# A state update moved away from the linear output it shares its accumulator banks with

### What is the reference?

```python
# attention, per 128-token block: meta keys + previous block + own block
s = jnp.einsum('...tkgd,...skd->...kgts', q, k) * (HEAD_DIM ** -0.5)
p = jax.nn.softmax(jnp.concatenate([jnp.where(mask, s, NEG_INF), sink], axis=-1), axis=-1)[..., :-1]
o_attn = jnp.einsum('...kgts,...skd->...tkgd', p.astype(v.dtype), v)
# recurrence, per chunk and head
q_d = q * jnp.exp(b); k_d = k * jnp.exp(-b); k_end = k * jnp.exp(b_last - b)   # b = cumsum(log_f)
scores = jnp.where(causal, jnp.einsum('bnthd,bnshd->bnhts', q_d, k_d), 0.0)
o_intra = jnp.einsum('bnhts,bnshv->bnthv', scores, v)
chunk_state = jnp.einsum('bnshd,bnshv->bnhdv', k_end, v)
S_next = jnp.exp(b_last)[..., None] * S + chunk_state
o_inter = jnp.einsum('bnthd,bnhdv->bnthv', q_d, S)
o_hg = rms_norm(o_intra + o_inter, norm_g) * jax.nn.silu(hg)
merged = jax.nn.sigmoid(ga) * o_attn + jax.nn.sigmoid(gb) * o_hg
```

### What was edited?

The entries of each block are put into `back` in another order. Before, `hgo` and `hgu` of a block were one entry. After, in passes 1, 3 and 4, `hgo` is one entry, the attention item that used to follow the pair is the next, and `hgu` is an entry of its own behind it, directly ahead of the next block's `hga`. As a dense product goes ahead of every entry, `hgo` and `hgu` now have two dense products and one attention item between them. Pass 2 (`SSTATE`) keeps the pair. Nothing else changes: the products, the sizes, the banks and the waits are the same.

```diff
-        heads = [s for m in range(4) for s in ([("hga", m)], [("hgo", m), ("hgu", m)])]
         rest = back[8:] + [[("av",) + items[-1]]]
-        back = back[:8] + [s for pair in zip(heads, rest) for s in pair] + rest[len(heads):]
+        back = back[:8]
+        for m in range(4):
+            heads = [("hgo", m), ("hgu", m)]
+            back += [[("hga", m)], rest.pop(0)] + ([heads, rest.pop(0)] if st == SSTATE else [heads[0:1], rest.pop(0), heads[1:2]])
+        back += rest
```

### What does the profiler show before the change?

The page is one execution under the profiler, slowest core; times in us unless marked ns, Lnnn a source line. Parts: engine busy times, 40 slices in busy tenths (PEclk is TensorE's granted clock), DMA queues, the critical chain, the costliest instruction groups (busy, mean ns, idle before and its releaser), DMA issues.

```text
span 1425.7 us, 26980 instructions; the slowest of 8 cores (1414.6 to 1425.7 us)
## 1 busy us (share of the span) xinstructions
PE 1260.2 (88%) x8436; PEld 629.2 (44%) x8436; DVE 949.3 (67%) x1913; ACT 730.3 (51%) x1286; POOL 218.1 (15%) x277
## 2 busy tenths in 40 slices
PE   3878879988999998789998999979999987976996
PEld 1544434444444444344443444434554443433442
DVE  1545664786566677586996676766887576785645
ACT  2565667634555457436654467426564446524520
POOL 1220230102001220213432210001001120000002
PEclk9899999999999999999999999999999999988998
DMA  9999999896789972655987862533333466332442
GB/s 149 217 219 219 197 177 199 206 230 175 182 204 216 199 226 100 205 178 178 262 253 217 212 173 92 205 114 116 123 119 130 148 129 196 125 121 103 148 153 114
DMA packets 63242, 247.01 MB, mean 173 GB/s; under 512 B 5232, under 2 KB 25968, under 8 KB 40384
## 3 DMA queue, kind: packets, MB, share of 16 engines
q1 hardware_dynamic: 51184, 197.73, 41.6%
q0 software_dynamic: 11920, 47.55, 22.9%
HBM read 241.01 MB, written 60.97 MB: 212 GB/s over the span
## 4 chain that ended last, share of the span: by engine, by line
PE 59%; DVE 13%; DMA 11%; issue 8%; ACT 4%; POOL 3%; DVEq 1%; SPq 0%; ACTq 0%; POOLq 0%
PE pb L658 28%; PE pb L665 16%; PE pb L989 9%; DMA ss_wbuf<-W 5%; DMA sb_wbuf<-Wb 3%; DVE sb_stat L1250 2%; DMA sb_wbuf<-W 2%; DVE sb_S L1393 1%; DMA Wb<-ss_wbuf 1%; POOL sb_rs L1566 1%; PE pb L675 1%; DVE sp_x L1440 1%; POOL sb_rs L1564 1%; PE pb L702 1%; DVE sp_rg L1438 1%
## 5 line engine op out<-in xcount | busy, mean ns | idle before, releaser
L658 PE MATMUL pb<-sp_ke,sb_wbuf 128*128 128x512 bf16 x1408 | 318.8, 380 | 5.9 <-DVE sp_kb L1421 1.5
L658 PEld LDWEIGHTS pb<-sp_ke,sb_wbuf 128*128 128x128 bf16 x1408 | 133.6, 98 | 156.7 <-issue 10.6
L665 PE MATMUL pb<-sb_wbuf,sp_xTb 128*128 128x512 bf16 (+1 forms) x576 | 136.3, 385 | 9.8 <-DVE sp_bufA L1450 6.5
L665 PE MATMUL pb<-sb_wbuf,sb_xTb 128*128 128x512 bf16 (+1 forms) x576 | 129.6, 374 | 0.9 <-ACT sb_v_st L1080 0.6
L1216 ACT ACTIVATE sp_rg<-pb 128x512 f32<-128x512 f32 x88 | 52.6, 598 | 124.7 <-PE pb L658 123.6
L1100 ACT ACTIVATE sb_tg<-pb 128x512 f32<-128x512 f32 x108 | 64.3, 595 | 99.9 <-PE pb L665 96.0
L989 PE MATMUL pb<-sb_wbuf,sb_xe 128*128 128x512 bf16 x448 | 99.0, 379 | 3.8 <-DMA sb_wbuf<-W 2.2
L1355 DVE TENSOR_TENSOR sb_xe<-sb_xe,sb_masks 128x512 bf16<-128x512 bf16 x136 | 55.1, 425 | 67.1 <-ACT sb_xe L1131 64.5
L665 PE MATMUL pb<-sb_wbuf,sp_kb 128*128 128x512 bf16 x352 | 87.9, 397 | 12.2 <-DVE sp_x L1450 6.1
L658 PE MATMUL pb<-sb_xTb,sb_wbuf 128*128 128x512 bf16 x384 | 92.7, 393 | 3.3 <-ACT sp_bufA L1143 1.9
L1564 POOL TENSOR_SCALAR sb_rs<-sb_mv 128x1 f32<-128x1 f32 x35 | 21.6, 617 | 416.0 <-DVE sb_mv L1252 415.9
(11 more groups left out here) (278 smaller groups left out, 2245.7 us busy)
## 6 DMA issues: line engine op xcount, KB each, us to landing
sb_wbuf<-Wb SPq DMA_DIRECT2D x110, 1024.0 KB, 6.1
sb_wbuf<-W POOLq DMA_DIRECT2D x29, 1024.0 KB, 12.1
Wb<-sb_wbuf SPq DMA_DIRECT2D x27, 1024.0 KB, 11.1
sb_xe<-xtok SPq DMA_DIRECT2D x34, 256.0 KB, 5.7
y<-sp_x SPq DMA_DIRECT2D x16, 512.0 KB, 3.1
Wb<-W POOLq DMA_DIRECT2D x10, 512.0 KB, 14.2
sp_bufA<-s SPq DMA_DIRECT2D x10, 512.0 KB, 5.7
hs<-sp_bufA SPq DMA_DIRECT2D x10, 512.0 KB, 5.3
```

What stands on the lines that cost most here:

```text
L658: ins = pe.matmul(pb[b][:, 0:n], lhsT=w[:, k, c4 * 128:(c4 + 1) * 128], rhs=rhs(k), start=(k == 0), stop=(k == 7))
L665: ins = pe.matmul(pb[b][0:m, a:512], lhsT=lhs(k), rhs=w[:, k, a:512], start=(k == 0), stop=(k == 7))
```

### What were the times without the change?

| what | value |
|---|---|
| time of the runs, median | 1427.93 us (1424.89 to 1471.83) |
| profiled execution, its own time | 1426.7 us |
| profiled execution, span of the slowest core | 1425.7 us |
| spans of the 8 cores | 1414.6 to 1425.7 us |
| TensorE busy with matmuls | 1260.2 us (88% of the span) |
| VectorE busy | 949.3 us (67%) |
| ScalarE busy | 730.3 us (51%) |
| GpSimd busy | 218.1 us (15%) |

### What happened to the run time?

The edit cost 1.0% of the run time.

The changed kernel takes 1440.3 us (median, 1437.73 to 1458.47) where the kernel before takes 1428.86 us. The ratio is 1.0102, with a 95% interval from 1.0052 to 1.0152: about 1% slower. A second measurement of the same kernel gave 1.0096 (1.0080 to 1.0111). The median of the eight cores' spans goes from 1419.5 to 1430.9 us, so the loss is on all cores and not on one. In some executions, of any kernel, the cores of one die run at a lower granted clock and take longer; the ratios leave those out.

A forecast was written before the change was run, and what follows sets the result against it. The prediction took TensorE's dense products to set the pace in this stretch. Of 11 us of waits that could go, about 5 return and some 2 only move: about 4 us gained, 1424 us, range 1415 to 1431 us.

The forecast's parts named there:

- the wait of the meta scores for VectorE's masking: Meta scores right behind the recurrence's scores: their wait, 1.8 us in pass 3, was to stay, since the two still follow each other.
- the scores' wait for the update: Next block's scores, needing the bank of the update's first half: 0.5 us at each of three boundaries per pass, 4 to 5 in all.
- The two waits of the update on its banks: TensorE's update waits for ScalarE's copy-out and VectorE's reading: 7.3 and 5.5 us over all passes; at most 11 us can go.
- Some 2 us that only move: Late in a pass, where VectorE is behind, a wait taken away turns up at the next bank: some 2 us not gained.
- The way to the other side: At nine block boundaries VectorE's backlog makes scores wait 1.5 us each, 13.5 against 11 saved: about 1432 us; no separate chance given.

### Why was the prediction wrong?

The prediction was a gain of about 4 us, to 1424 us, with a range of 1415 to 1431 us. The kernel lost about 11 us.

**Main cause.** The change leaves the state update alone in its entry, and ScalarE's in-order queue pays for it. Before, ScalarE copied out and squared the block's output while VectorE updated the state, and its own copies of the state came behind that almost without waiting. Now the copies have nothing ahead of them: ScalarE waits 41.5 us for the state over the kernel, not 15.3. Behind them in its queue is the tanh of the next dense product, then come VectorE's gate and masking, and TensorE waits for that masking. With only those copies moved one entry later, the three affected stretches (from first to last gate tanh of a pass) fell from 77.7, 82.4 and 71.4 us to 74.8, 79.9 and 68.6 us. That is 8.2 of the 10.0 us that they had lost, although TensorE's waits for the state update stayed at 10.7 us; those roughly make up for the 10.0 us of the update's own waits that went. In the whole kernel's time about half of the loss was gone (0.5% above before and not 1.0%), with two runs only. Against a kernel that keeps the pair and only has a list as long, the stretches had lost 13.9 us, and 5.7 of them stay. The Trainium skill, "TensorE: Matmul & The Clock Gate", in the section "Architectural detail: the array is 16× 32×32, not 1× 128×128", says that the queues of ScalarE and VectorE are strictly first in, first out; this trace agrees, with the tanh of a product finished at 259.06 us starting at 262.86 us, right behind the copies.

**What turned small waits into 10 us.** TensorE's waits in the three stretches grew by only 2.5 us. They became longer one by one, up to 2.2 us, and behind such waits (a pair of 1.94 and 1.97 us in pass 1, single ones of 2.18 and 1.94 us in pass 3) the granted clock fell to 0.50 for some 3.4 us, which costs 1.7 us. The time lost to the clock grew from 3.4 to 10.3 us in the three stretches. Filling part of the idle time with repeated matmuls took it down to 5.1 us and shortened the stretches by 4.2 us in spite of the added work, though the whole kernel's time did not move (1.0101). The same page of the Trainium skill, in "Part 1: The HAM clock gate", says that TensorE's activity is what releases the lower level; here the falls follow waits, and the return comes in the dense work behind them.

**The steps that failed.** The prediction let the wait of the meta scores for VectorE's masking stand as it was, and it put the clock at nothing, without a reason. The runs showed 3.6 us more of that wait, through ScalarE's copies, and 6.9 us more lost to the clock. The main cost that it did name, the scores' wait for the update, it put at half of what it was (4 to 5 us, not 9.4).

Point by point:

- *The two waits of the update on its banks go, 11 us at most.* Right: they fell from 12.8 to 2.8 us.
- *The next block's scores will find their bank unread, 0.5 us at each of three boundaries, 4 to 5 us in all.* The place was right and the size was half of what came. These waits grew from 2.5 to 11.9 us, 9.4 us in all. The estimate counted VectorE's 2.15 us for the update, but not enough for how far back in its queue the update begins: at one boundary it started 2.75 us after the update's matmuls had ended.
- *The wait of the meta scores for the masking stays.* Wrong: it grew from 5.8 to 9.4 us. The step followed the order on TensorE alone, and not that the masking hangs on a gate, the gate on a tanh, and the tanh on state copies ahead of it in ScalarE's queue.
- *Some 2 us that only move.* Right in kind, far too small. With other banks for the scores the waits moved on to the attention scores and the kernel took 1.0223 of the time before. With one more dense product between update and scores the waits of the scores in pass 3 fell from 4.4 to 1.9 us, those of the meta scores rose from 2.3 to 5.2 us, and the stretches of passes 1 and 3 gained only 0.3 and 0.6 us.
- *The way to the other side: VectorE's backlog makes the scores wait 13.5 us more, 1432 us.* The sign was right, though these waits grew by only 9.4 us. VectorE was late in part because it waited for ScalarE, and there was no term for the clock, which is 6.9 of the 10.0 us in the stretches.
- *Not considered:* in pass 4 the last state update (2.15 us on VectorE, shortly before the last gates) now stands in VectorE's queue close ahead of the merge's first row, which came 2.4 us later after the last gate. With output and update one dense product apart that gap was 2.2 us shorter than before.

What is not the cause: a longer list. With output and update kept together and the list made as long by empty entries, the kernel took 0.9981 (0.9961 to 1.0001) of the time before. Splitting the two with a single dense product already costs 0.5% (1.0050), and there too a copy of the state that waits (1.99 us) holds back a tanh, a gate and a masking, for which TensorE waits 2.52 us with the clock falling behind.

Still open: the 1.4 us in the merge of pass 1, which the kernel with the pair kept and the longer list has as well; and how much of the total the clock alone is worth, as the repeated matmuls improved the stretches and not the sum.

### What carries over to other kernels?

When a step moves in a shared order of work, follow it through every engine's in-order queue, and ask what stands behind each of its parts: a copy that waits holds back a tanh that has nothing to do with it. Two steps put together may look like a cause of small waits, and yet let one engine work on the first while another works on the second; several shorter waits can be cheaper than two of 2 us, because the long ones also cost TensorE its clock. In pass 1 the kernel before waited 4.7 us, none longer than 1.7, and lost nothing to the clock in the median core; the changed one waited 5.3 us, two of them nearly 2, and lost 1.7. So in a sum of waits, look at the longest ones as well as the total.

### What was unexpected of the hardware?

- The granted clock fell to 0.50 behind single waits of TensorE of only 2.18 and 1.94 us, with dense work on both sides; a fall cost 1.7 us. The same wait doesn't always bring it: with the copies moved, the wait of 1.94 us in pass 1 had a fall behind it on two of the eight cores.
- Adding 80 small matmuls to a stretch made it shorter: 71.4 to 69.3 us in pass 4.
- The stretches are far more repeatable than the whole: those of the changed kernel were 77.7, 82.4, 71.4 and then 77.7, 82.5, 71.5 us, while its runs ranged from 1437.73 to 1458.47 us. For changes this small the stretch tells where the time went better than the total does, but not what the whole is worth: the repeated matmuls shortened the stretches alone.
